# A broadcast behind the last query unit, spaced query transposes, and score banks in turn over all chunks, in a hybrid convolution and latent attention layer

**Trace summary.** The page is one execution under the profiler, slowest core; times in us unless marked ns, Lnnn a source line. Parts: engine busy times, 40 slices in busy tenths (PEclk is TensorE's granted clock), DMA queues, the critical chain, the costliest instruction groups (busy, mean ns, idle before and its releaser), DMA issues.

```text
span 526.8 us, 9040 instructions; the slowest of 8 cores (524.2 to 526.8 us)
## 1 busy us (share of the span) xinstructions
PE 494.9 (94%) x3512; PEld 461.7 (88%) x3512; DVE 355.1 (67%) x640; ACT 287.0 (54%) x557; POOL 37.9 (7%) x52
## 2 busy tenths in 40 slices
PE   3998998999999999999999998989999999979995
PEld 1568998999999999999999997879889898879974
DVE  1559889688787868699867774635444444687665
ACT  2346493846645566656998664343433344754362
POOL 1000060000000000089300000000000000000000
PEclk9999999999999999999999998999999999979999
DMA  7999974995999999144875960000000000444732
GB/s 219 331 330 317 326 244 140 259 288 180 274 284 267 288 272 312 42 126 135 219 237 169 253 185 0 1 1 1 1 2 1 0 1 1 159 129 152 240 121 80
DMA packets 24370, 86.75 MB, mean 165 GB/s; under 512 B 2950, under 2 KB 3207, under 8 KB 23816
## 3 DMA queue, kind: packets, MB, share of 16 engines
q1 hardware_dynamic: 24328, 86.17, 53.3%
HBM read 83.02 MB, written 3.15 MB: 164 GB/s over the span
## 4 chain that ended last, share of the span: by engine, by line
PE 65%; DVE 14%; DMA 7%; ACT 6%; issue 4%; SPq 3%; DVEq 0%; ACTq 0%
PE psum L1508 19%; PE psum L1509 18%; PE psum L1510 18%; DMA raw_b<-in_xt 4%; DVE w_lo L735 3%; DMA raw<-in_xt 3%; PE psum L1676 3%; ACT f_hi L835 2%; DVE ang L1197 2%; DVE f_lo L735 2%; PE psum L1660 2%; PE psum L1662 2%; ACT w_hi L835 1%; DVE qt_lo L1380 1%; SPq L648 1%
## 5 line engine op out<-in xcount | busy, mean ns | idle before, releaser
L1508 PE MATMUL psum<-h_lo,w_hi 128*128 128x256 f32 (+1 forms) x472 | 136.0, 288 | 1.7 <-DVE w_lo L735 1.7
L1509 PE MATMUL psum<-h_hi,w_lo 128*128 128x256 f32 (+1 forms) x472 | 134.8, 286 | 0.0
L1510 PE MATMUL psum<-h_hi,w_hi 128*128 128x256 f32 (+1 forms) x472 | 134.1, 284 | 0.0
L1508 PEld LDWEIGHTS psum<-h_lo,w_hi 128*128 128x128 f32 x472 | 89.1, 189 | 2.6 <-issue 2.5
L735 DVE TENSOR_TENSOR w_lo<-raw,w_hi 128x1024 fp32r<-128x1024 f32 (+1 forms) x58 | 74.3, 1282 | 24.7 <-ACT w_hi L835 24.4
L1509 PEld LDWEIGHTS psum<-h_hi,w_lo 128*128 128x128 f32 x472 | 89.0, 189 | 0.0
L1510 PEld LDWEIGHTS psum<-h_hi,w_hi 128*128 128x128 f32 x472 | 88.8, 188 | 0.0
L835 ACT ACTIVATE w_hi<-raw 128x1024 fp32r<-128x1024 f32 (+1 forms) x58 | 60.2, 1038 | 13.0 <-PE psum L1510 8.5
L1393 DVE TENSOR_REDUCE row_max<-psum 128x1 f32<-128x512 f32 (+3 forms) x40 | 24.5, 611 | 54.2 <-PE psum L1662 33.4
L1017 ACT ACTIVATE pt_hi<-psum 128x512 fp32r<-128x512 f32 (+3 forms) x38 | 21.0, 554 | 55.3 <-PE psum L1676 55.3
L1508 PE MATMUL psum<-kn_lo,pt_hi 128*128 128x256 f32 x136 | 41.4, 304 | 1.9 <-DVE pt_lo L735 1.0
(11 more groups left out here) (261 smaller groups left out, 1169.1 us busy)
## 6 DMA issues: line engine op xcount, KB each, us to landing
raw<-in_w SPq DMA_DIRECT2D x45, 512.0 KB, 5.6
raw_b<-in_w SPq DMA_DIRECT2D x22, 512.0 KB, 5.9
ada_raw<-in_wada SPq DMA_DIRECT2D x16, 512.0 KB, 17.3
raw<-in_xall SPq DMA_DIRECT2D x10, 512.0 KB, 6.1
raw<-in_mo SPq DMA_DIRECT2D x8, 512.0 KB, 4.3
raw<-in_wo SPq DMA_DIRECT2D x8, 512.0 KB, 3.5
raw<-in_xt SPq DMA_DIRECT2D x7, 512.0 KB, 19.0
raw_b<-in_wada SPq DMA_DIRECT2D x6, 512.0 KB, 6.3
```

The source lines that it names most:

```text
L1508: pe.matmul(out_, a[0], b[1], start=start, stop=False)
L1509: pe.matmul(out_, a[1], b[0], start=False, stop=False)
L1510: return pe.matmul(out_, a[0], b[0], start=False, stop=stop)
```

**Starting point.**

| what | value |
|---|---|
| median of 3 runs | 529.94 us (529.54 to 531.38) |
| profiled execution, its own time | 528.61 us |
| its span, slowest core (the others from 524.2) | 526.8 us |
| TensorE busy | 494.9 us (94%) |
| VectorE busy | 355.1 us (67%) |
| ScalarE busy | 287.0 us (54%) |
| shares of the chain that ended last | TensorE 65%, VectorE 14%, DMA 7%, ScalarE 6% |
| mean granted TensorE clock | 0.989 of full |

**Task.**

```python
mod = c @ w_ada + b_ada
shift, scale, gate = jnp.split(mod, 3, axis=-1)
h = rms_norm(x, g_pre) * (1.0 + scale) + shift
proj = h @ w_in     # a_v, a_b, a_c, a_z, q_lat, kv_lat, k_rope, b_z, gate_a, gate_b
y_a = (silu(a_z) * a_b * causal_dwconv3(a_c * a_v)) @ w_conv_out
q = rms_norm(q_lat, g_q) @ w_uq          # 8 heads, 128 + 64 rotary (apply_rope)
kv = rms_norm(kv_lat, g_kv) @ w_ukv      # k_nope and v of 8 heads; k_pe = apply_rope(k_rope)
o = causal_softmax(q @ k.T * (128 + 64) ** -0.5) @ v
y_b = (o * silu(b_z)) @ w_mla_out
m = sigmoid(gate_a) * y_a + sigmoid(gate_b) * y_b
x = x + gate * rms_norm(m @ w_out, g_post)
```

**Modification.** The eight diagonal matrices are built by VectorE behind its part of unit `zz` 6 and no longer in gate unit `ga` 1, in another place of SBUF; the two `gg` units come behind the last `qt` unit and no longer among the `ya` units. The four `qrt` units follow the gate products 3, 4, 6 and 7, where two followed product 3 and two product 6. Score chunks take banks 0 to 3 in turn across units, beginning with bank 1. TensorE waits before the attention for the `qt` units alone, and for the last user of each bank at the bank's first use; the low parts of the latents are waited for group by group.

```diff
@@ in _plan
+        if j in (3, 4, 6, 7):
+            _unit("qrt", (j % 3, j // 6))
         if j in (1, 2, 4, 5):
             _unit("qr", ((j - 1) % 3, j // 4), ("qr", j // 4))
-        if j in (3, 6):
-            for tb in range(TB):
-                _unit("qrt", (tb, j // 6))
...
         _behind("level", 2 * j, 2 * j + 2)
-        if j in (5, 6):
-            _unit("gg", j - 5)
...
                 _unit("qt", (pair, a), ("uk", pair // 2))
+    for half in range(2):
+        _unit("gg", half)
@@ the score banks
+_chunks = 0
...
-            _ch.append((_b, _c, len(_ch), _off + _c * CH, _w))
+            _chunks += 1
+            _ch.append((_b, _c, _chunks % 4, _off + _c * CH, _w))
@@ in build
-        diag = at("diag", R + 28, [KD, P])
+        diag = at("diag", R - 6, [KD, P])
@@ VectorE, unit ga 1
-                    dve.wait_ge(diag_ready, 2)
-                    for k in range(KD):
-                        ins = dve.tensor_scalar(diag[:, k, :], ident[:], g_col[:, k:k + 1], None, ALU.mult)
-                    ins.then_inc(diag_ready, 1)
@@ VectorE, units zz
+                    if i == KD - 2:
+
+                        dve.wait_ge(p_full, unit("kt", (SB // 4 - 1, KL)) + 1)
+                        dve.wait_ge(diag_ready, 2)
+                        for k in range(KD):
+                            ins = dve.tensor_scalar(diag[:, k, :], ident[:], g_col[:, k:k + 1], None, ALU.mult)
+                        ins.then_inc(diag_ready, 1)
@@ TensorE, before and in the attention
-            for n in range(N_UNITS - 8, N_UNITS):
-                wait_free(pe, n)
-            pe.wait_ge(kn_lo_r, SB // 4)
+            for pair in range(HEADS // 2):
+                for a in range(KL):
+                    wait_free(pe, unit("qt", (pair, a)))
+
+            def first_use(b):
+
+                wait_free(pe, N_UNITS - 1 - (N_UNITS - 1 - b) % 8)
...
                     if use >= 1:
                         pe.wait_ge(s_free[s_bank], use)
+                    else:
+                        first_use(s_bank)
...
                     if k >= 2:
                         pe.wait_ge(t_free[k % 2], k // 2)
+                    else:
+                        first_use(4 + k)
...
+                        if key == 0 and b < 2:
+                            first_use(6 + b)
+                        if b == key and b % 4 == 0:
+                            pe.wait_ge(kn_lo_r, b // 4 + 1)
```

**After the run.** The kernel now needs 0.83% less time.

The changed kernel takes 525.91 us (median of 4 runs, the quickest 525.47) against 530.34 us for the kernel before beside it: ratio 0.9917, 95% interval 0.9901 to 0.9934, which is 4.4 us less. One run of it in which four cores were granted a clock of 0.82 to 0.85 is in the median but not in the ratio. The prediction said 525.4 us, 4.5 us less. The profiled execution took 526.23 us with a span of 524.4 us on core 4; TensorE is busy 493.8 us.

A forecast was written before the change was run, and what follows sets the result against it. TensorE was taken to bound the kernel where the change acts, busy 494.9 of 526.8 us. The terms 1.3 + 1.2 + 1.1 + 0.9 = 4.5 us took 529.9 to 525.4 us, range 523.4 to 528.0 us.

The forecast's parts named there:

- Spaced transposes: Second token block's rotated query: spacing removes both TensorE waits, 2.0 us in all; counted as 1.3 us.
- Relief where the broadcast stood: Between the W_A products: 1.78 us of broadcast matmuls leave, VectorE and ScalarE keep part; 1.2 us gained.
- The broadcast in the gap: Behind the query units: the broadcast falls into TensorE's 1.8 us wait for the last qt_lo, costing about nothing.
- The clock: After that idle stretch: granted clock 0.62 over four us cost about 1.5 us; filling the gap returns 1.1 us.
- The banks: Attention, waits for exponentials: the larger, 1.7 us, stays; the other goes as new scores take the unused bank; 0.9 us.
- The way to the slower side: Before the query splits: diagonal products do not fit, gap and low clock stay, 531 us; slower by over 0.3% 0.03.

**Why the prediction was right, and where its terms were off.**

The change takes 4.4 us off (530.34 to 525.91 us, ratio 0.9917), and 4.5 us was forecast. No single term carries it. The main cause is that waits of TensorE, in a kernel in which it is busy 94% of the span, were removed or filled: 1.2 us from the spaced transposes, 2.1 us from the broadcast behind the query units (of which 1.5 us is the clock that no longer falls and 0.6 us the relief at the old place) and 1.3 us from the turning banks. These three, each measured by undoing that part alone, make 4.6 us; by the marks in the traces the changed kernel is 4.5 us ahead at the last scores (245.2 against 249.7 us from the first gate A). The parts are read from such marks, one traced execution of each kernel: the intervals of the measured ratios are too wide to tell 1.2 us from nothing (0.9930 to 0.9965 with the transposes back in pairs, 0.9901 to 0.9934 for the whole change).

- **Spaced transposes: forecast 1.3 us, measured 1.2.** TensorE waited twice 1.0 us for the rotated queries, and both waits went. The last gate A came 2.05 us sooner, but the first W_A product was read only 1.2 us sooner: TensorE now came early to VectorE's weight splits, and waited 0.80 us for one of them in the second product, where before it did not wait there. With the transposes in pairs again the waits were back and the first scores 1.2 us later. That VectorE no longer built the diagonal matrices in the gate stage did nothing there: with them back it was 26.3 us long, as without.
- **Relief where the broadcast stood: forecast 1.2 us of 1.78, measured 0.6.** This is the term that was sized wrong, by a factor of two. The 1.78 us of broadcast matmuls stood between the products with W_A, and the prediction let VectorE and ScalarE keep 0.6 us of them. With the broadcast and its diagonals put back, TensorE came to the first query product 1.7 us later, so the work had been on TensorE's path; but at the last gate B only 0.65 us of it was left. VectorE was busy 25.97 of 26 us from 229 to 255 us with splits, level steps and the products with gate A, and the query stage had to wait for what it had piled up. With the level step (a latent times its scale plus a bias, on VectorE) cut to 16 of 256 columns the same move was worth 1.8 us, its whole length. The prediction had seen the saturated VectorE and took off a third for it; two thirds were lost.
- **The broadcast in the gap: forecast free, measured free.** Before, TensorE stood idle 1.76 us until the last low part of the queries was split. The 1.78 us of broadcast filled that exactly; from the last gate B to the first scores it took 32.05 us both before and after. The new, finer waits ahead of the attention were changed with it and not undone alone; with the old waits and the gap filled, the first scores to the first transposes took the same 7.5 us, and with the banks not turned the rest of the attention took the same 119.2 us as before; so they gained nothing by themselves.
- **The clock: forecast 1.1 us, measured 1.5.** Before, the granted clock was 0.62 from 320 to 324 us on the slowest core, so 1.2 GHz for part of it, after TensorE's idle 1.76 us; that was so in five of eight cores. Afterwards it was 1.00 there in all eight. The first scores to the first transposes took 9.0 us before on the cores whose clock fell, and 7.5 us after. Without the idle time the clock did not fall: the kernel before with eight useless matmuls in it, nothing moved, kept its clock in all cores, took the same 7.5 us, and was faster by 0.25% (0.14 to 0.36), about 1.3 us. The prediction counted the loss as 1.5 us and then took something off for doubt; all of it came back. An idle time of that length does not always do this: 1.68 us of waiting for exponentials later on left the clock at 1.00 on every core, and why is open.
- **The banks: forecast 0.9 us, measured 1.3.** TensorE waited twice for exponentials, 1.7 and 1.0 us. The prediction said that the longer wait would stay, because the units on both sides have four chunks, and that the other would go. It did stay, but one side was misread: the score matmuls that wait 1.7 us are those of block 8 (512, 512 and 128 keys), a unit of three chunks. What counts is the unit ahead, blocks 6 and 7, whose four chunks leave no bank unused. The other wait, block 10 behind block 9, both of three chunks, went as forecast. With every unit beginning with the same bank the 1.0 us was back and the last scores came 1.3 us later, all of it at this one place. The prediction had 0.9 us, a little under the wait, and the restart behind it cost some 0.3 us more.
- **The way to the slower side did not come about.** The eight diagonal products took 1.65 us of VectorE just ahead of the query splits, in 1.8 us of idle time. They fitted with 0.41 us to spare on the slowest core, and that idle time ended with ScalarE's part of the split. An estimate from these numbers: one more weight split of 1.22 us on VectorE would not have fitted there.

The sum was nearer than its terms, and that is luck: the relief was set 0.6 us too high, and the clock and the banks 0.4 us too low each.

**What to carry to other kernels.**

An idle time of the busiest engine costs its length, and on TensorE perhaps the clock after it: here 1.76 us of idle time cost a further 1.5 us on the cores whose clock fell, and 1.68 us elsewhere nothing further. Work that must be done anyway, and that needs little of the engine that is late there, is best put into such a gap. But taking work off TensorE somewhere pays only as far as its feeders keep up: look at the busy share of VectorE in the stretch (25.97 of 26 us here) and count a small part of the saving, or relieve VectorE first. Buffers numbered afresh in each unit leave one unused in the short units; numbered in turn over all of them, that buffer takes a wait away at no cost (1.3 us here).

**What the runs showed of the hardware.**

The clock's fall is not the same on all cores. In one execution of the kernel before, with the same 1.76 us of idle time on every core, it fell to the lower level on cores 0, 3, 4, 5 and 7, and stayed at 1.00 on 1, 2 and 6. The stretch from 320 to 324 us was granted 0.62 on core 0, and on core 1 it reads (busy us of PE, PEld, DVE, ACT, POOL, then the clock, DMA share, GB/s):

```profile
320.00:324.00 4.00, 4.00 (x30) 3.71 (x30) 1.45 (x5) 1.06 (x5) 0.00 (x0) 1.00 0.00 0
```

Since the slowest core counts, it is paid as if it fell everywhere. It is not a property of the core: with the broadcast put back it fell on cores 0, 2, 3, 4 and 7, and with VectorE's level step cut short as well on 1, 3, 4 and 7. A second fall, which the change does not touch, comes on every core of every trace some 16 us behind the last scores, around idle times of 1.4 and 2.2 us; on core 0 of the kernel before:

```profile
464.00:468.00 4.00, 2.49 (x12) 2.52 (x13) 2.12 (x4) 2.90 (x4) 0.00 (x0) 0.54 0.65 212
```

VectorE's split of a 128x1024 weight tile takes longer where GpSimd is busy. Groups of VectorE in the kernel before, core 0: 229 to 255 us, with GpSimd busy 25.17 of 26 us, then 265 to 300 us and 200 to 225 us, with GpSimd idle (busy us, mean ns, idle before):

```profile
L735 DVE TENSOR_TENSOR w_lo<-raw,w_hi 128x1024 fp32r<-128x1024 f32 x7 | 12.4, 1778 | 0.0
```

```profile
L735 DVE TENSOR_TENSOR w_lo<-raw,w_hi 128x1024 fp32r<-128x1024 f32 x13 | 15.9, 1225 | 5.9 <-ACT w_hi L835 5.9
```

```profile
L735 DVE TENSOR_TENSOR w_lo<-raw,w_hi 128x1024 fp32r<-128x1024 f32 x3 | 3.7, 1223 | 1.5 <-ACT w_hi L835 1.5
```

1778 against 1225 ns: seven such splits cost some 7 x 0.55 = 3.9 us more in the very stretch in which VectorE is the limit. DMA traffic does not explain it: the DMA share is 0.46 in the first stretch, and 0.75 and 0.50 in the other two. This fits what the Trainium skill states in "GPSIMD Engine Reference", section "Specifications": GpSimd shares its SBUF interfaces with VectorE, with contention for instructions that read two SBUF inputs, as this one does. A run without GpSimd's work in that stretch was not made, so the cause is argued and not shown.

ScalarE's table load at the mean of the latents (L895) takes 1.28 us and lies on the chain at 259.28 us (changed kernel, core 4):

```profile
258.68 0.58 ACT L983 ACTIVATE qd_hi<-psum 128x512 fp32r<-128x512 f32 x1
259.28 1.28 ACT L895 ACT_TABLE_LOAD   x1
260.57 0.21 ACT L895 ACTIVATE kv_t<-kv_t 128x16 f32<-128x16 f32 x1
```

The Trainium skill, "ScalarE: Activation LUTs", section "What ACT_TABLE_LOAD costs", gives about 1283 ns for the load, and the trace agrees. It adds a drain of about 1380 ns to every switch; the trace shows none, as the activations on either side follow within 0.02 us.

The part ahead of the change differs from one execution to the next. The first gate A was read at 197.8 us in the profile before (median of the cores) and at 199.15 us in that of the changed kernel, and at 197.95 to 199.55 us in the others. The two profiled spans are thus only 2.4 us apart (526.8 and 524.4), where the times are 4.4 us apart: stages are better compared from a mark behind that part.
